# Adding the last two channel blocks of squares on GpSimd ahead of TensorE's sums

### What does this kernel compute?

```python
def rms_norm(x, g):
    xf = x.astype(jnp.float32)
    y = xf * lax.rsqrt(jnp.mean(xf * xf, axis=-1, keepdims=True) + NORM_EPS)
    return (y * g.astype(jnp.float32)).astype(x.dtype)

x = x + FFN_RESIDUAL_WEIGHT * swiglu(h, ffn1_w_gate[l], ffn1_w_up[l], ffn1_w_down[l])
h = rms_norm(x, mix_norm[l])                          # n2
z = h @ w_in[l] + b_in[l]
...
return rms_norm(x, final_norm)                        # end of block one: with
xn = rms_norm_2(h, norm_mix[l])                       # the next, n5
proj = xn @ w_in[l]
...
hn = rms_norm_2(h, norm_xa[l])                        # n6
xq = rms_norm_2((hn @ xa_w_q[l]).reshape(b, s, XA_HEADS, XA_HEAD_DIM), xa_q_norm[l])
```

### Which lines change?

GpSimd adds the two blocks that are left in n2, n5 and n6, and in the gained set of n5. TensorE sums one block for each half of the tokens in place of two, and n5's first sums move from k = 1 to k = 3 of the second slab, just ahead of the key sums.

```diff
             def norm_sums(st):
 
-                pe.wait_ge(*signal(st + "_ps", 3))
-                for c in range(2):
-                    for b in range(TB):
-                        t = slice(c * T + b * P, c * T + (b + 1) * P)
-                        ins = mm(Q[0][:, T + b:T + b + 1], sq[:, 0, t], ones[:, 0:1],
-                                 start=c + b == 0, stop=c == 1, skip_group_check=True)
+                pe.wait_ge(*signal(st + "_hs", 1))
+                for b in range(TB):
+                    ins = mm(Q[0][:, T + b:T + b + 1], sq[:, 0, b * P:(b + 1) * P], ones[:, 0:1],
+                             start=b == 0, stop=True, skip_group_check=True)
                 if st != "n5":
                     ins.then_inc(S(st + "_ss"), 1)
 
             def gained_sums():
 
-                pe.wait_ge(*signal("n5_ps2", 3))
-                for c in range(2):
-                    for b in range(TB):
-                        ins = mm(Q[0][:, T + 2 + b:T + 3 + b], xn[:, c, b * P:(b + 1) * P], ones[:, 0:1],
-                                 start=False, stop=c == 1, skip_group_check=True)
+                pe.wait_ge(*signal("n5_hs2", 1))
+                for b in range(TB):
+                    ins = mm(Q[0][:, T + 2 + b:T + 3 + b], xn[:, 0, b * P:(b + 1) * P], ones[:, 0:1],
+                             start=False, stop=True, skip_group_check=True)
                 ins.then_inc(S("n5_ss"), 1)
...
             def latent_hook(k):
-                if k == 1:
+                if k == 3:
                     norm_sums("n5")
-                elif k == 3:
                     key_sums()
                 elif k == 5:
                     gained_sums()
...
                     G.tensor_tensor(sq[:, 0, :], sq[:, 0, :], sq[:, j, :], ADD).then_inc(S(st + "_ps"), 1)
                     if st == "n5":
+                        if j == 3:
+                            norm_halves("n5")
                         if j > 1:
                             pool.wait_ge(*signal("n5_ps2", j - 1))
                         G.tensor_tensor(pairs(xn, 0), pairs(xn, 0), pairs(xn, j), ADD).then_inc(S("n5_ps2"), 1)
+                        if j == 3:
+                            pool.wait_ge(*signal("n5_ps2", 3))
+                            G.tensor_tensor(xn[:, 0, :], xn[:, 0, :], xn[:, 1, :], ADD).then_inc(S("n5_hs2"), 1)
...
             norm_pairs("n2")
-            pool.wait_ge(*signal("n2_ps", 3))
+            norm_halves("n2")
+            pool.wait_ge(*signal("n2_hs", 1))
             pool.wait_ge(*signal("n2_ss", 1))
...
             norm_pairs("n6")
+            norm_halves("n6")
             pool.wait_ge(*signal("xa_pv", 2))
```

### What did one profiled run look like?

How to read it: one execution, slowest core, us unless ns; L and a number is a source line. 1 busy time by engine, 2 the same in 40 slices (tenths; PEclk the granted TensorE clock), 3 DMA queues, 4 the chain that set the end, 5 groups by cost and what they waited for, 6 DMA issues and landing times.

```text
span 969.6 us, 20487 instructions
## 1 busy us (share of the span) xinstructions
PE 960.1 (99%) x8286; PEld 943.8 (97%) x8286; DVE 689.9 (71%) x1081; ACT 535.2 (55%) x775; POOL 123.3 (13%) x81
## 2 busy tenths in 40 slices
PE   7999999999999999999999999999999999999998
PEld 7999999999999999999999999989999999999998
DVE  4766766467869968877767655687697688788752
ACT  6545455345658964465544465477565665455531
POOL 0211110000026100002111102300001022223100
PEclk9999999999999999999999999999999999999999
DMA  7776575555454454575666674245245355665761
GB/s 245 217 214 204 185 239 180 182 152 185 150 199 153 135 170 135 173 258 178 209 187 206 206 233 154 88 143 173 87 140 172 125 174 163 193 207 173 251 208 63
DMA packets 169086, 172.37 MB, mean 178 GB/s; under 512 B 5684, under 2 KB 166974, under 8 KB 168894
## 3 DMA queue, kind: packets, MB, share of 16 engines
q1 hardware_dynamic: 169006, 171.45, 55.5%
q10 hardware_dynamic: 16, 0.00, 0.0%
HBM read 170.39 MB, written 1.06 MB: 177 GB/s over the span
## 4 chain that ended last, share of the span: by engine, by line
PE 96%; DVE 2%; DMA 1%; ACT 1%; issue 0%; SPq 0%; DVEq 0%
PE acc L730 86%; PE part L776 1%; PE acc L776 1%; DMA xraw<-in_x 1%; PE part L816 1%; PE part L840 1%; DVE wl L474 1%; PE part L1124 1%; PE part L826 1%; DVE al L1906 0%; PE part L860 0%; PE part L1114 0%; PE part L1320 0%; PE part L1301 0%; PE part L1147 0%; PE part L939 0%
## 5 line engine op out<-in xcount | busy, mean ns | idle before, releaser
L455 ACT ACTIVATE wh<-raw 128x1024 fp32r<-128x1024 f32 (+2 forms) x292 | 317.2, 1111 | 270.5 <-PE acc L730 122.7
L474 DVE TENSOR_TENSOR wl<-raw,wh 128x1024 fp32r<-128x1024 f32 (+3 forms) x294 | 391.1, 1370 | 54.0 <-ACT wh L455 52.2
L730 PE MATMUL acc<-ah,wh 128*128 128x256 f32 x1520 | 424.7, 279 | 0.7 <-DVE al L1906 0.3
L730 PE MATMUL acc<-al,wh 128*128 128x256 f32 x1520 | 420.8, 277 | 0.0
L730 PE MATMUL acc<-ah,wl 128*128 128x256 f32 x1520 | 420.7, 277 | 0.0
L730 PEld LDWEIGHTS acc<-ah,wh 128*128 128x128 f32 x1520 | 285.3, 188 | 4.7 <-issue 3.6
L730 PEld LDWEIGHTS acc<-al,wh 128*128 128x128 f32 x1520 | 285.4, 188 | 0.1
L730 PEld LDWEIGHTS acc<-ah,wl 128*128 128x128 f32 x1520 | 285.4, 188 | 0.0
L2769 POOL TENSOR_TENSOR sil<-sil,rstd 128x512 f32<-128x512 f32 x33 | 61.5, 1863 | 307.6 <-ACT sil L1427 215.5
L730 PE MATMUL acc<-hh,wh 128*128 128x256 f32 x352 | 97.4, 277 | 0.0
L730 PE MATMUL acc<-hh,wl 128*128 128x256 f32 x352 | 97.3, 276 | 0.0
(11 more groups left out here) (444 smaller groups left out, 1525.6 us busy)
## 6 DMA issues: line engine op xcount, KB each, us to landing
raw<-in_ffn_w_up SPq DMA_DIRECT2D x33, 1024.0 KB, 5.3
raw<-in_ffn_w_down SPq DMA_DIRECT2D x24, 1408.0 KB, 6.3
raw<-in_w_in SPq DMA_DIRECT2D x33, 1024.0 KB, 5.3
raw<-in_ffn_w_gate SPq DMA_DIRECT2D x32, 1024.0 KB, 5.3
raw<-in_w_out SPq DMA_DIRECT2D x8, 1024.0 KB, 4.9
raw<-in_w_proj_attn SPq DMA_DIRECT2D x4, 1024.0 KB, 4.9
raw<-in_w_proj_mlstm SPq DMA_DIRECT2D x4, 1024.0 KB, 5.6
raw<-in_xa_w_kv SPq DMA_DIRECT2D x4, 1024.0 KB, 4.9
```

What stands on the lines that cost most here:

```text
L455: nc.scalar.activation(wh[:, slot, a * nw:b * nw], raw[:, slot, a * nw:b * nw], ACT.Copy).then_inc(S("w_hi"), 1)
L474: nc.vector.tensor_tensor(wl[:, slot, a * nw:b * nw], raw[:, slot, a * nw:b * nw], f(wh[:, slot, a * nw:b * nw]), SUB).then_inc(S("w_lo"), 1)
L730: ins = mm(dst, a, b, start=st and q == 0, stop=en_ and q == 2, skip_group_check=True)
```

### How fast was the old version?

| | |
|---|---|
| median of three runs | 971.31 us (971.18 to 971.42) |
| profiled execution, its own time | 971.32 us |
| its span | 969.6 us |
| PE (TensorE matmul) busy | 960.1 us, 99% |
| DVE (VectorE) busy | 689.9 us, 71% |
| ACT (ScalarE) busy | 535.2 us, 55% |
| POOL (GpSimd) busy | 123.3 us, 13% |
| chain that ended last, by engine | PE 96%, DVE 2%, DMA 1%, ACT 1% |

### Faster or slower?

New time over old: 0.9987, so close to no change.

The changed kernel takes 969.68 us (median of 22 runs, 967.56 to 971.26) against 971.03 us for the kernel before (22 runs, 969.31 to 972.46). The ratio is 0.9987, with a 95% interval of 0.9981 to 0.9993: 1.26 us less by the ratio (971.03 x 0.0013; by the interval 0.7 to 1.8 us), within 0.2%. In the later experiments the executions of every kernel that ran more than once, the one before among them, fell into two groups, up to 973.4 and from 974.2 us, so the ratios there have wide intervals and their readings go by stretches of the traces.

A forecast was written before the change was run, and what follows sets the result against it. TensorE, busy 99% of the span, was taken to bound the kernel; 0.8 + 0.1 us from n5 and 0.1 to 0.4 each from n2 and n6 made 1.1 to 1.7 us less: 970.1 us, range 969.4 to 971.1.

The forecast's parts named there:

- four places at 0.40 us each, half of 0.81: Squares' sums of n2, n5, n6 and n5's gained sums: halving four fp32 matmuls saves about 0.40 us each, 1.6 in all.
- moving n5's first sums next to the key sums saves 0.1 us: In n5, one change-over between kinds of matmul goes, perhaps 0.1 us saved.
- n2 and n6 can each wait up to 0.3 us, which leaves 0.1 of the 0.4: At n2's and n6's sums, TensorE may await GpSimd's halves up to 0.3 us; gain 0.1 to 0.4 us each.
- the half addition takes the longer of its two times, 1.60 us, where VectorE is splitting weights (making their low parts) at the time: GpSimd's 128x256 addition ahead of each sum: copies took 0.80 and 1.60 us; the long one assumed beside VectorE's splits.
- the n5 sums are ready in time: In n5, gained halves come by about 629.5, before TensorE at 630.47 less 0.4 us; squares ready well before k = 3.
- some of it may be given back at a later wait for a weight split: Behind the changed places, part of the 1.1 to 1.7 us saving may be lost waiting for a split; no size given.
- The way to the other side: GpSimd additions triple beside VectorE; n2, n5, n6 each stall TensorE 0.6 us beyond savings: 973.3 us; slower by over 0.2%: 0.04.
- The sum: Whole kernel: 0.8 + 0.1 us from n5, 0.1 to 0.4 each from n2 and n6, so 1.1 to 1.7 us less.

### Why was the prediction right, and which of its terms were off?

The main cause of the outcome: GpSimd now makes one more addition ahead of each set of sums (the half addition, 128x256), so half of the one-column matmuls is gone from a TensorE that was busy 99% of the span. Each place that does not wait for GpSimd gets 0.45 us for it (0.81 us for four matmuls, 0.36 for two). n5 has two such places, the sums of its squares and of its squares with the final norm's gain (the gained sums), and gave 0.89 us. In n2 and n6 the half additions come too late, TensorE stood idle for 0.30 and 0.23 us, and the two gave 0.22 and 0.14 us. The sum of 1.25 us, from two traces, fits the 1.26 us by the times (ratio 0.9987, 0.9981 to 0.9993, or 0.7 to 1.8 us).

- **Forecast: four places at 0.40 us each, half of 0.81.** The mechanism held, the size was a little small: 0.45 us. An fp32 matmul is recorded as two passes, and each of the four passes that went was worth 0.11 us (0.45 over four). What is left of a set is less than half of it, 0.36 us, as right behind a product the second pass of a set starts 0.03 us after the first (626.76 and 626.79 in n5) and the others 0.11 apart, before and after alike. A pass of one column thus costs as much as a product of 256 columns, 0.113 us; each has its own load of 128x128 weights (0.19 us, overlapped). That the load sets this pace is inferred, as no run varied it. The Trainium skill, "TensorE: Matmul & The Clock Gate", section "Back-to-back issue gap", says that in a stream of load and matmul pairs the spacing is set by both; this trace fits that, with 0.11 us for one column and 0.113 for 256.
- **Forecast: moving n5's first sums next to the key sums saves 0.1 us.** This step failed. With these sums put back to their old place (k = 1) and all else changed, the stretch of n5 from the second slab's first product to the first product behind the last sums stayed at 5.16 us (5.15 with the move, 6.04 before the change). The products between the sums did run 0.09 us shorter with the move, but the key sums took 0.52 us in place of 0.43, as right behind other sums their second pass too comes 0.11 us after the first and not 0.03. That n5 as a whole gave 0.89 us where 0.9 was forecast is luck: two places at 0.45 in place of 0.40 made up for this 0.1 us.
- **Forecast: n2 and n6 can each wait up to 0.3 us, which leaves 0.1 of the 0.4.** This held: idle 0.30 and 0.23 us, and from the last product ahead of the sums to the first behind them 0.07 and 0.15 us less than before (0.93 to 0.86 and 0.78). With the two sums put six products later the idle time vanished, the same additions were still 1.60 us long, and these stretches fell to 0.47 and 0.48 us. So the wait, and no fixed cost of the change-over, held these two back. Part of what it costs comes after it: behind the idle time the two matmuls took 0.47 us to the next product (199.02 to 199.49, 742.19 to 742.66) and not 0.36. n2 gave 0.22 us and not 0.1, by a step that the prediction did not have: behind the wait its 36 products ran at 0.1135 us each and not at 0.1176, which is worth 0.15 us. Without it the sum would be 1.10 us, at the edge of the forecast.
- **Forecast: the half addition takes the longer of its two times, 1.60 us, where VectorE is splitting weights (making their low parts) at the time.** It took 1.60 us in n2 and n6 and 1.59 in n5's squares, each begun while a split was running. But a split beside it is not the whole condition: in n8 the addition took 0.79 us, begun 0.12 us ahead of a split (786.59 and 786.71) that ran beside it for the rest. There the split was the longer one, 1.75 us where splits without an addition beside them take 1.21. n5's gained half addition took 1.07 us. VectorE paid in n2 and n6 too: its group of splits at n2 went from 5.05 to 5.60 us and at n6 from 2.78 to 3.33. No product of TensorE behind n2 or n6 came to wait for a split, so on TensorE this cost nothing. Of VectorE in the kernel before:

```profile
197.12 5.05 DVE L474 TENSOR_TENSOR wl<-raw,wh 128x1024 fp32r<-128x1024 f32 x4 [0.59 <-ACT wh L455]
...
741.44 2.78 DVE L474 TENSOR_TENSOR wl<-raw,wh 128x1024 fp32r<-128x1024 f32 x2 [0.59 <-ACT wh L455]
```

and after:

```profile
196.72 5.60 DVE L474 TENSOR_TENSOR wl<-raw,wh 128x1024 fp32r<-128x1024 f32 x4 [0.59 <-ACT wh L455]
...
739.89 3.33 DVE L474 TENSOR_TENSOR wl<-raw,wh 128x1024 fp32r<-128x1024 f32 x2 [0.59 <-ACT wh L455]
...
786.71 1.75 DVE L474 TENSOR_TENSOR wl<-raw,wh 128x1024 fp32r<-128x1024 f32 x1
```

The Trainium skill, "SBUF — State Buffer", section "Who interferes with whom", says that a VectorE tensor_tensor with both inputs in SBUF and a GpSimd instruction that reads SBUF contend for one shared port. This trace agrees in kind: begun beside a running split the addition took 0.81 us more than in n8, and the groups of splits took 0.55 us more than before.

- **Forecast: the n5 sums are ready in time.** They were, with 1.75 and 0.97 us to spare. The gained halves were there at 628.39, 1.1 us ahead of the 629.5 forecast: n5 itself came 0.66 us sooner, and their addition took 1.07 us and not the 1.60 put in.
- **Forecast: some of it may be given back at a later wait for a weight split.** It was not: from the spread of n5's root over the partitions to n6's last product ahead of its sums TensorE took 109.95 us in both traces (633.48 to 743.43 and 631.93 to 741.88).
- **The way to the other side: GpSimd's additions and VectorE's splits slow each other until n2, n5 and n6 each stall TensorE by 0.6 us beyond the saving.** They did slow each other, by 0.81 and 0.55 us, but the sums' idle time was only 0.30 us in n2 and 0.23 in n6, and none in n5.
- **The sum.** Forecast were 1.1 to 1.7 us and 970.1 us; it came to 1.26 us and 969.68 us. Of the 0.42 us between 970.1 and 969.68, 0.28 is the kernel before, which took 971.03 us in 22 runs and 971.31 in the three that the forecast started from. Of the 1.7 us between the two profiled executions 0.39 us was there before the change acts and is no part of its effect.

What stays open is whether the times would split over the places as the traces do: with n5 alone, and with n2 and n6 alone, the ratios were 0.9999 and 0.9998, and 0.9975 and 1.0002, each with an interval of about 0.003 to either side.

### What carries over to other kernels?

Here a pass of one moving column cost as much as one of 256 (0.11 us), each with its own weights to load, so count passes and not columns: taking two fp32 matmuls, four passes, off a full TensorE gave 0.45 us. Before work is moved to a helper engine, compare when its result will be there with when the main engine comes, and use the helper's time behind a neighbour that is already running (1.60 us) and not the one it has when it starts first (0.79 us). Where it comes late by a few tenths, move the consumer behind a few products: six of them took away the whole wait in this kernel.

### What did the runs show of the hardware that was not expected?

TensorE's products of 256 columns have two paces at the same granted clock of 1.00: about 0.1133 and 0.1178 us from start to start. In n2, the 36 products behind the sums (30 where the sums were put six products later) ran at 0.1135 to 0.1138 us in the four traces where TensorE had stood idle ahead of the sums, and at 0.1176 to 0.1179 us in the four where it had not. In n6 the idle time did not decide it: with it the pace was 0.1176, 0.1179 and 0.1176 us, and once 0.1138. The same two paces show in the loop of the third feed-forward; busy time in a stretch of 40 us there (columns: stretch, its length, then busy time and count of each engine, granted clock, DMA share, GB/s), in the kernel before:

```profile
850.00:890.00 40.00, 40.00 (x355) 40.00 (x354) 32.70 (x47) 19.64 (x22) 10.71 (x4) 1.00 0.60 188
```

and in the execution with a span of 975.3 us of the kernel that has the change in n2 and n6 alone:

```profile
850.00:890.00 40.00, 40.00 (x342) 40.00 (x341) 31.42 (x47) 18.92 (x22) 10.77 (x4) 1.00 0.55 171
```

TensorE is busy throughout in both and does 355 and 342 products, at a clock of 1.00. One turn of that loop takes 10.88 us at the one pace and 11.31 at the other, so the eight turns that differ make 3.4 us, more than the whole change. Of the eight traces, the four with spans of 973.1 to 975.3 us show 342 products in this stretch, and the four with 967.9 to 969.6 us show 355 or 356. What sets the pace was not found.
